# The recurrence's output with tokens on partitions, its squares summed along the free axis, and its turn by DMA

**Profiler page.** How to read it: one execution, slowest core, us unless ns; L and a number is a source line. 1 busy time by engine, 2 the same in 40 slices (tenths; PEclk the granted TensorE clock), 3 DMA queues, 4 the chain that set the end, 5 groups by cost and what they waited for, 6 DMA issues and landing times.

```text
span 1452.5 us, 25458 instructions; the slowest of 8 cores (1446.3 to 1452.5 us)
## 1 busy us (share of the span) xinstructions
PE 1420.3 (98%) x7858; PEld 669.8 (46%) x7858; DVE 805.1 (55%) x1230; ACT 664.3 (46%) x1204; POOL 608.2 (42%) x973
## 2 busy tenths in 40 slices
PE   4999999999999998999999999999999999999998
PEld 1545455455454544444444444444444444444443
DVE  3376665756557475536635645745644644654652
ACT  3886777776778574323313313413322323322322
POOL 3274554745546464425415414514424423422430
PEclk9999999999999999999999999999999999999999
DMA  9987666676755899660050061041033024013002
GB/s 193 192 145 179 139 172 143 156 158 131 181 127 150 165 195 176 208 193 15 1 174 30 1 159 44 2 131 58 15 95 95 15 62 128 15 59 102 30 1 87
DMA packets 126612, 156.96 MB, mean 108 GB/s; under 512 B 93712, under 2 KB 93840, under 8 KB 126480
## 3 DMA queue, kind: packets, MB, share of 16 engines
q1 hardware_dynamic: 117824, 124.40, 31.7%
q0 software_dynamic: 8656, 30.94, 12.5%
HBM read 124.90 MB, written 39.32 MB: 113 GB/s over the span
## 4 chain that ended last, share of the span: by engine, by line
PE 95%; DMA 3%; DVE 1%; issue 1%; POOL 0%; ACT 0%; SPq 0%; DVEq 0%; POOLq 0%; ACTq 0%
PE ps L742 41%; PE ps L752 21%; PE ps L621 15%; PE ps L731 7%; PE ps L652 4%; DMA xr<-x 2%; PE ps L703 1%; DMA wi<-w_in 1%; PE ps L713 1%; PE ps L642 1%; PE ps L631 1%; PE ps L673 1%; PE ps L692 0%; PE ps L685 0%; PE ps L662 0%
## 5 line engine op out<-in xcount | busy, mean ns | idle before, releaser
L742 PE MATMUL ps<-uT,wg 128*128 128x512 bf16 x1408 | 318.6, 380 | 3.9 <-DVE actT L1016 3.7
L742 PE MATMUL ps<-uT,wu 128*128 128x512 bf16 x1408 | 317.8, 379 | 0.0
L752 PE MATMUL ps<-wd,actT 128*128 128x512 bf16 x1408 | 306.5, 379 | 0.0
L621 PE MATMUL ps<-uT,wi 128*128 128x512 bf16 x1024 | 237.7, 382 | 0.9 <-DVE uT L921 0.9
L742 PEld LDWEIGHTS ps<-uT,wg 128*128 128x128 bf16 x1408 | 137.7, 98 | 170.2 <-issue 6.9
L752 PEld LDWEIGHTS ps<-wd,actT 128*128 128x128 bf16 x1408 | 137.7, 98 | 166.2
L742 PEld LDWEIGHTS ps<-uT,wu 128*128 128x128 bf16 x1408 | 137.4, 98 | 165.4 <-issue 0.7
L1139 POOL TENSOR_SCALAR R<-R,csts 128x512 f32<-128x512 f32 x176 | 164.2, 933 | 85.1 <-ACT R L894 84.3
L888 ACT ACTIVATE R<-ps 128x512 f32<-128x512 f32 x176 | 104.5, 593 | 205.8 <-DVE R L1006 143.4
L1016 DVE TENSOR_TENSOR actT<-ps,R 128x512 bf16<-128x512 f32 x176 | 120.2, 687 | 138.2 <-PE ps L742 102.7
L894 ACT ACTIVATE R<-R 128x512 f32<-128x512 f32 x176 | 109.2, 629 | 185.7 <-DVE R L1006 146.4
(11 more groups left out here) (119 smaller groups left out, 1526.8 us busy)
## 6 DMA issues: line engine op xcount, KB each, us to landing
xr<-x SPq DMA_DIRECT2D x34, 512.0 KB, 5.0
h_mid<-xr SPq DMA_DIRECT2D x32, 512.0 KB, 4.9
xa<-h_mid SPq DMA_DIRECT2D x32, 512.0 KB, 4.8
xr<-h_mid SPq DMA_DIRECT2D x32, 512.0 KB, 3.7
out<-xr SPq DMA_DIRECT2D x32, 512.0 KB, 2.7
xa<-x SPq DMA_DIRECT2D x30, 512.0 KB, 4.7
wi<-w_in POOLq DMA_DIRECT2D x11, 512.0 KB, 15.3
wg<-w_gate POOLq DMA_DIRECT2D x11, 512.0 KB, 18.2
```

The lines of the kernel that those rows point to most:

```text
L621: ins = mm(ps[bank[piece][0]][:, 0:T], lhsT=wt[:, kc, m * P:(m + 1) * P], rhs=uT[t % 2][:, kc, :], start=(kc == 0), stop=(kc == KC - 1))
L742: ins = mm(ps[bank[piece][0]][:, 0:T], lhsT=wbt[w][:, kc, m * P:(m + 1) * P], rhs=vT[:, kc, :], start=(kc == 0), stop=(kc == KC - 1))
L752: ins = mm(ps[bank[piece][0]][:, 0:512], lhsT=actT[:, c, s * P:(s + 1) * P], rhs=wbt[w][:, c % 4, :], start=(c == 0), stop=(c == NFC - 1))
```

**Timings so far.**

- median of three runs: 1454.24 us
- the profiled execution's own time: 1454.03 us
- its span (core 5, the slowest): 1452.5 us
- spans of the eight cores: 1446.3 to 1452.5 us
- TensorE busy, granted clock of the cores: 1420.3 us (98%), 0.995 to 0.998
- VectorE, ScalarE, GpSimd busy: 805.1, 664.3, 608.2 us
- TensorE busy in the stretch 0 to 40 us: 19.05 us
- TensorE busy in 125 to 210, 210 to 295 and 295 to 380 us: 85.00 us of each 85
- VectorE, ScalarE, GpSimd busy in 295 to 380 us: 49.55, 60.47, 36.21 us
- DMA share in 295 to 380 us and in 740 to 1100 us: 0.73 and 0.25
- TensorE's waits of the whole span: 15.8 (start), 4.2, 3.7, 0.9, 0.3, 0.2 us
- chain of waits that ended last: TensorE 95%, DMA 3%, VectorE 1%

**Reference program.**

```python
hq, hf, hi, hg, att = jnp.split(u @ w_in[l], ...)          # 512 each, att 768
o_hg = hgrn2_chunkwise(q_hg, k_hg, v_hg, log_f)            # 4 heads, DV = 128
o_hg = rmsnorm(o_hg, hg_norm_w[l]).reshape(B, S, 512)      # mean of squares over the 128 of a head
o_hg = (o_hg * jax.nn.silu(hg)).astype(h.dtype)
o_att = sliding_window_attention_with_sinks(aq, ak, av, sinks[l])
mix = jnp.concatenate([o_hg, o_att], axis=-1)
h = h + mix @ w_out[l]
v = rmsnorm(h, norm_ffn_w[l])
gate = causal_depthwise_conv(v @ w_gate[l], conv_w[l], conv_b[l])
h = h + (jax.nn.silu(gate) * (v @ w_up[l])) @ w_down[l]
return rmsnorm(h, final_norm_w)
```

**Change tried.** Scores are made with all 128 queries of a block in one matmul per head. The output matmuls swap their operands: queries and masked scores are stationary, state and values move, so that tokens come out on partitions. ScalarE's squares then are summed by VectorE along the free axis, four numbers per token, and GpSimd makes the inverse roots with a power, in place of TensorE's matmul with ones and ScalarE's logarithm and exponential. The gate's projection `g` also gives tokens on partitions, and GpSimd multiplies it with the norm's weight, apart from the chain (`gs`). VectorE scales with one instruction per head into `oh`, and `oh` is turned into `mixT` by a DMA transpose (`hx`), in the last two tiles by TensorE and ScalarE (`oh`, words `J`). The pieces stand at other places of the lists.

```diff
 FIRST "pe":
-T-4 T-3 T-2 T-1 f0 f1 v0 v1 q0 q1 f2 T0 T1 v2 f3 v3 j0 j1 j2 ak q2 j3 g0 g1 T2 g2 T3 g3 av q3
+T-4 T-3 T-2 T-1 f0 f1 v0 v1 q0 q1 f2 T0 T1 v2 f3 v3 j0 j1 j2 ak q2 j3 av g0 g1 T2 g2 T3 g3 q3
 PERIOD "pe":
-a00 u0 f0 s0 a01 f1 o0 v0 a10 u1 v1 s1 a11 v2 q0 p0 yp0 yp1 r0 q1 s2 a20 f2 f3 v3 o1 a21 y00 r1 q2
-p1 u2 j0 a30 j1 a31 s3 o2 u3 j2 r2 j3 p2 y01 y10 y11 o3 ak p3 r3 q3 g0 g1 g2 g3 y20 av y21
+a00 u0 f0 s0 a01 f1 o0 v0 a10 u1 v1 s1 a11 v2 q0 p0 yp0 yp1 q1 s2 a20 f2 f3 v3 o1 a21 y00 q2
+p1 u2 j0 a30 j1 a31 s3 o2 u3 j2 j3 p2 y01 y10 y11 o3 ak p3 q3 g0 g1 g2 g3 y20 av y21
 PERIOD "dve":
-s0 c0 u0 b0 b1 u1 s1 d0 yp0 q0 yp1 s2 q1 c1 m0 b2 b3 y00 d1 u2 m1 q2 s3 d2 fx u3 m2 y01 c2 y10 y11
-c3 d3 q3 av y20 m3 y21
+s0 c0 u0 b0 b1 u1 s1 d0 yp0 q0 r0 yp1 s2 q1 m0 c1 b2 b3 y00 r1 d1 u2 m1 q2 s3 r2 d2 fx u3 m2 y01 c2
+y10 y11 r3 c3 d3 m3 q3 av y20 y21
 PERIOD "pool":
-s0 x00 x01 b0 P0 s1 b1 s2 x10 x11 m0 x20 b2 P1 x21 m1 s3 b3 m2 x30 x31 m3
+s0 x00 x01 b0 h0 P0 s1 b1 s2 r0 x10 x11 h1 x20 b2 P1 x21 r1 h2 s3 b3 r2 h3 x30 x31 r3
 PERIOD "sp":
-t0 i0 l0 zp k0 w2 k1 k2 i1 l1 t1 l2 t2 l3 i2 i3 k3 t3 z0 w3 z1 z2 w4 w5
+t0 i0 l0 zp k0 h0 w2 k1 k2 i1 l1 h1 t1 h2 l2 t2 l3 i2 i3 k3 t3 h3 z0 w3 z1 z2 w4 w5
 LAST "pe":
-s0 a00 G0 o0 a01 u0 G1 s1 a10 u1 G2 a11 U0 G3 p0 U1 u2 r0 a20 yp0 U2 G4 p1 U3 G5 a21 I0 s2 o1 G6 yp1
-s3 a30 U4 I1 r1 a31 U5 p2 G7 y00 G8 U6 y01 o2 G9 r2 p3 G10 y10 I3 I2 y11 y20 o3 U7 U8 r3 U9 G11 U10
-U11 y21 y30 y31
+s0 a00 G0 o0 a01 u0 G1 s1 a10 u1 G2 a11 U0 G3 p0 U1 u2 a20 yp0 U2 G4 p1 U3 G5 a21 I0 s2 o1 G6 yp1
+s3 a30 U4 I1 a31 U5 p2 J0 G7 y00 G8 U6 y01 o2 G9 p3 J1 G10 y10 I3 I2 y11 J2 y20 o3 U7 U8 U9 G11 U10
+U11 J3 y21 y30 y31
...
 TensorE
+                elif kind == "g":
+                    t, s = key
...
+                    for kc in range(KC):
+                        wt = wi[2 + kc // 4][:].rearrange("p (a b) -> p a b", b=512)
+                        ins = mm(ps[bank[piece][0]][:, 0:512], lhsT=uT[t % 2][:, kc, s * P:(s + 1) * P], rhs=wt[:, kc % 4, :], ...)
...
                     for h in range(4):
-                        mm(ps[BANK_H1][:, h * 64:(h + 1) * 64], lhsT=k[:, h, c0:c0 + P], rhs=q[:, h, c0 + 64:c0 + P], ...)
-                    for h in range(4):
-                        ins = mm(ps[BANK_H1][:, 256 + h * 64:320 + h * 64], lhsT=k[:, h, c0:c0 + P], rhs=q[:, h, c0:c0 + 64], ...)
+                        ins = mm(ps[BANK_H1][:, h * P:(h + 1) * P], lhsT=k[:, h, c0:c0 + P], rhs=q[:, h, c0:c0 + P], ...)
...
-                        mm(ps[BANK_O][:, o0:o0 + P], lhsT=Sbf[s % 2][:, h, :], rhs=qtT[t % 2][:, h, c0:c0 + P], start=True, stop=False)
-                        mm(ps[BANK_O][:, o0 + 64:o0 + P], lhsT=v, rhs=Z[s % 2][:, 0, h, :], start=False, stop=False)
-                        ins = mm(ps[BANK_O][:, o0:o0 + 64], lhsT=v, rhs=Z[s % 2][:, 1, h, :], start=False, stop=True)
+                        mm(ps[BANK_O][:, o0:o0 + P], lhsT=qtT[t % 2][:, h, c0:c0 + P], rhs=Sbf[s % 2][:, h, :], start=True, stop=False)
+                        ins = mm(ps[BANK_O][:, o0:o0 + P], lhsT=Z[s % 2][:, h, :], rhs=v, start=False, stop=True)
...
-                elif kind == "h7":
-                    line.wait_ge(*ev("sq", *key))
-                    bank_wait(piece)
-                    mm(ps[BANK_H1][:, 0:512], lhsT=ones[:], rhs=sq[:], start=True, stop=True).then_inc(sems["ss"], 1)
...
+                elif kind == "oh":
...
+                    for c in range(4):
+                        ins = eng.transpose(out=pv[:, c, :], in_=oh[s % 2][:, c * P:(c + 1) * P], identity=ident[:])
...
                 elif kind == "out":
-                    line.wait_ge(*ev("mixa", t, s))
+                    line.wait_ge(*heads_turned(t, s))
...
 ScalarE
-                    act(out=sq[:], in_=ps[BANK_O][:], func=AF.Square).then_inc(sems["sq"], 1)
-                elif kind == "h7":
...
-                    act(out=rs[s % 2][:], in_=ps[BANK_H1][:], func=AF.Ln, scale=1.0 / P, bias=EPS).then_inc(sems["lnr"], 1)
-                    line.wait_ge(*ev("lnr", *key))
-                    act(out=rs[s % 2][:], in_=rs[s % 2][:], func=AF.Exp, scale=-0.5).then_inc(sems["rs"], 1)
+                    act(out=sqf[:], in_=ps[BANK_O][:].rearrange("p (h v) -> p h v", v=P), func=AF.Square).then_inc(sems["sq"], 1)
...
 VectorE
+                elif kind == "h7":
...
+                    eng.tensor_reduce(out=rss[:, s % 2, :], in_=sqf[:], axis=mybir.AxisListType.X, op=ALU.add).then_inc(sems["ss"], 1)
                 elif kind == "h9":
...
-                    stt(out=mixT[:, 0:4, cs], in0=ps[BANK_O][:].rearrange("p (h t) -> p h t", t=P), scalar=hgw, in1=rs[s % 2][:].rearrange("p (h t) -> p h t", t=P), op0=ALU.mult, op1=ALU.mult).then_inc(sems["mixa"], 1)
+                    for h in range(4):
+                        hs = slice(h * P, (h + 1) * P)
+                        ins = stt(out=oh[s % 2][:, hs], in0=ps[BANK_O][:, hs], scalar=rss[:, s % 2, h:h + 1], in1=gsil[:, s, hs], op0=ALU.mult, op1=ALU.mult)
+                    ins.then_inc(sems["mixa"], 1)
...
 GpSimd
-                    eng.tensor_tensor(out=rv, in0=rv, in1=gsil[:, :, s * P:(s + 1) * P], op=ALU.mult).then_inc(sems["rg"], 1)
+                elif kind == "gs":
...
+                    eng.tensor_tensor(out=gv, in0=gv, in1=hgw.unsqueeze(1).to_broadcast([P, 4, P]), op=ALU.mult).then_inc(sems["rg"], 1)
+                elif kind == "h7":
...
+                    eng.tensor_scalar(out=rv, in0=rv, scalar1=1.0 / P, scalar2=EPS, op0=ALU.mult, op1=ALU.add).then_inc(sems["sv"], 1)
+                    line.wait_ge(*ev("sv", *key))
+                    eng.tensor_tensor(out=rv, in0=rv, in1=nhalf.to_broadcast([P, 4]), op=ALU.pow).then_inc(sems["rs"], 1)
...
 SyncE
+                elif kind == "hx":
+                    t, s = key
+                    line.wait_ge(*ev("mixa", t, s))
+                    if t > 0:
+                        line.wait_ge(*ev("ho", t - 1, s, 1))
+                    signal(eng.dma_start_transpose(out=mixT[:, 0:4, s * P:(s + 1) * P], in_=oh[s % 2][:]), piece)
```

More of the change, by code:

```diff
@@ L25 @@
 C_LBL = 0
-C_HGW = 8
+C_HGW = 238
 C_SINK = 9
@@ L32 @@
 C_BV = 110
-NCST = 238
-W_IN_FM = [512, 1024, 1536, 0]
+NCST = 366
+W_IN_FM = [512, 1536, 0]
+W_IN_HG = 1024
 W_IN_HI = 2048
@@ L54 @@
     "dve": """
-c-4 c-3 c-2 c-1 T-3 T-1 b0 b1 c0 c1 q0 q1 b2 b3 fx q2 c2 c3 q3 av
+c-4 c-3 c-2 c-1 T-3 T-1 b0 b1 c0 c1 q0 q1 b2 b3 fx q2 av c2 c3 q3
 """,
@@ L95 @@
     "act": """
-s0 n0 n1 a00 f0 v0 a01 a10 o0 s1 a11 e0 f1 v1 r0 f2 a20 s2 v2 v3 e1 a21 f3 a30 o1 n2 j0 r1 a31 j1 ak
-I0 e2 s3 n3 I1 o2 j2 e3 r2 I2 o3 j3 r3 g0 g1 g2 I3 g3 fx
+s0 n0 n1 a00 f0 v0 a01 a10 o0 s1 a11 e0 f1 v1 f2 a20 s2 v2 v3 e1 a21 f3 a30 o1 n2 j0 a31 j1 ak
+I0 J0 e2 s3 I1 n3 o2 J1 j2 e3 I2 J2 o3 j3 g0 g1 g2 I3 J3 g3 fx
 """,
     "dve": """
-s0 u0 c0 b0 c1 yp0 s1 yp1 d0 u1 d1 b1 b2 s2 m0 u2 q0 s3 b3 q1 m1 c2 q2 c3 y00 q3 d2 m2 y01 y10 y11
-av fx u3 d3 m3 y20 y21
+s0 u0 c0 b0 c1 yp0 s1 yp1 d0 u1 d1 r0 b1 b2 s2 m0 u2 q0 s3 b3 r1 q1 m1 c2 q2 c3 y00 q3 r2 d2 m2 y01
+y10 y11 av r3 fx u3 d3 m3 y20 y21
 """,
     "pool": """
-s0 x00 s1 x01 b0 x10 x11 s2 m0 b1 x20 x21 s3 b2 m1 b3 x30 m2 Wg0 x31 Wu0 m3 Wg1 Wu1 Wg2 Wu2 Wg3 Wu3
-Wg4 Wu4 Wg5 Wu5 Wg6
+s0 x00 s1 x01 h0 b0 x10 x11 r0 s2 b1 h1 x20 x21 s3 b2 r1 h2 b3 x30 r2 h3 Wg0 x31 Wu0 r3 Wg1 Wu1 Wg2 Wu2
+Wg3 Wu3 Wg4 Wu4 Wg5 Wu5 Wg6
 """,
@@ L169 @@
     "act": {
-        "na": ("sqr",), "ot": ("ote",), "final": ("fsq",), "f": ("fA", "fC"), "e": ("kt", "eb"), "fx": ("fx",), "g": ("gsil",), "j": ("aq",), "v": ("vt",),
-        "ak": ("akc", "ak"), "h1": ("sbf",), "h3": ("sq",), "h7": ("lnr", "rs"), "a1": ("ex0", "ex1"), "gate": ("gb",), "silu": ("sl",),
+        "na": ("sqr",), "ot": ("ote",), "oh": ("ohe",), "final": ("fsq",), "f": ("fA", "fC"), "e": ("kt", "eb"), "fx": ("fx",), "g": ("gsil",), "j": ("aq",), "v": ("vt",),
+        "ak": ("akc", "ak"), "h1": ("sbf",), "h3": ("sq",), "a1": ("ex0", "ex1"), "gate": ("gb",), "silu": ("sl",),
     },
@@ L174 @@
         "nc": ("ubf",), "final_c": ("fin",), "b": ("zs", "fD", "md"), "fx": ("fe", "lc"), "q": ("qt",), "av": ("vcar", "av"),
-        "h1": ("z1",), "h2": ("st",), "h9": ("mixa",), "a4": ("dn0", "dn1", "dr", "oa0", "oa1"), "out": ("hadd",),
+        "h1": ("z1",), "h2": ("st",), "h7": ("ss",), "h9": ("mixa",), "a4": ("dn0", "dn1", "dr", "oa0", "oa1"), "out": ("hadd",),
         "conv": ("cv1", "cv2"), "prod": ("act",), "down_ev": ("dadd",),
     },
-    "pool": {"b": ("sub", "kx"), "h1": ("sp",), "h9": ("rg",), "ax": ("pm0", "pm1"), "gate": ("gh", "gc", "ca")},
+    "pool": {"b": ("sub", "kx"), "h1": ("sp",), "h7": ("sv", "rs"), "gs": ("rg",), "ax": ("pm0", "pm1"), "gate": ("gh", "gc", "ca")},
     "sp": {},
@@ L224, in piece_of @@
         return ("kt", t + 1, n)
+    if kind == "h":
+        return ("gs" if engine == "pool" else "hx", t, n)
     if kind == "n":
@@ L316, in make_plan @@
     words += [(w, NST - 1) for w in LAST[engine].split()]
-    plan = [piece_of(w, t) for w, t in words]
+    plan = [piece_of(w, t, engine) for w, t in words]
```

(80 more changed lines are left out.)

49 lines of the change are left out of this document (22 added, 27 removed), and 10 rows, old and new, of tables (WB_AFTER, place, wb_place).

**Effect.** Change in run time: +0.91%.

The changed kernel takes 1467.87 us (median) where the kernel before takes 1454.24 us: the ratio is 1.0091, with a 95% interval of 1.0078 to 1.0103, so it is some 13 us slower. I forecast 1446.5 us, faster, in a range up to 1454; the time lies outside.

What follows compares the result with a forecast made beforehand. TensorE was taken to bound the kernel where the change acts; 7.0 + 3.2 - 1.8 = 8.4 us saved gave 1445.8 us, and with one more microsecond for small waits it forecast 1446.5 us, range 1441.5 to 1454.

Steps and rivals of the forecast that it cites:

- TensorE bounds the kernel, so its stream decides.: In the first half's steady stretches TensorE is busy 85.00 us of each 85, so the time moves with its stream.
- The matmul with ones, 7.0 us: In TensorE's stream, the matmul with ones leaves: 0.22 us each, over 32 blocks a saving of 7.0 us.
- The scores, 3.2 us: On TensorE, eight score matmuls of 64 columns (0.33 us) become four of 128 (0.23 us); 32 blocks save 3.2 us.
- The transposes of the last two tiles, 1.8 us: TensorE gains four transposes in each of eight blocks, at 0.23 us for four: a cost of 1.8 us.
- VectorE has room at 49.55 us of 85.: VectorE gains a reduction and three instructions, some 1.2 us a block, off the path, being busy 49.55 us of 85.
- GpSimd trades one product for another.: On GpSimd, off the path, one product replaces another; no time was put on it.
- The output projection stands far enough behind to cover 4.2 us of landing.: An output projection mostly stands far enough behind its block's scaling to cover 4.2 us of DMA transpose landing.
- One more microsecond on small waits.: One microsecond added for small waits, at the first gate pieces, needing both weight halves at once, or in the last tile.
- The other side: Long chain in fixed orders frees output bank or mixT late; TensorE waits 0.6 us in 32 blocks: 1465 us, slower 0.07.

**Why the prediction was wrong.**

**The main cause of the measured outcome.** The change makes each block's recurrence output ready later, with the reduction and four scalings on VectorE and a turn behind them, and it puts new pieces into the fixed lists of VectorE, GpSimd and ScalarE ahead of pieces that TensorE waits for. The kernel became 13 us slower (ratio 1.0091). With the turns left out in all tiles it took 1458.9 us (1.0034), with VectorE's reduction and three of its four scalings left out 1460.9 us (1.0043), and with both left out 1453.6 us (0.9999): together they make up the 13 us, though not the gain that was forecast on top. They are not separate, as VectorE's work also delays the turn. The largest single part is the turn in the last two tiles: leaving it out besides the early ones ended the first half of the span 9.1 us earlier, of 17.9 us lost there. Its eight sets of four transposes account for only about 1.8 us by an estimate from their 0.23 us each; most of the rest is waiting, such as 3.4 us in which ScalarE's copy stood behind MLP pieces that were themselves waiting for VectorE, and matmuls at a lower clock behind the wait (eight took 3.22 us instead of 1.89). That part of the account is read from the trace, it was not isolated piece by piece.

**The step that failed.** The prediction put the whole new chain at nothing: VectorE's work and the turns by DMA were held to have room, and the turn in the last two tiles was priced at TensorE's transposes alone. Only one microsecond stood for small waits. The runs put the 13 us there, and the paragraphs below take the terms one by one.

**"TensorE bounds the kernel, so its stream decides."** Right as a reading of before, and the wrong measure for the change. TensorE had no waits in the steady tiles, but that was a schedule that just fitted, not room. One step of it: the query projection's bank came free just in time; the 0.22 us that the matmul with ones left free were turned into a wait, and the distance over that place, from the two output projections to the query projection, grew from 3.67 to 3.90 us.

**The matmul with ones, 7.0 us.** The size is right where nothing else is late: with GpSimd's product moved, the same distance fell to 3.46 us, 0.21 us less than before. With the turns and VectorE's extra work out as well, a steady tile took 0.87 us less than before, and it has four blocks.

**The scores, 3.2 us.** Mis-sized: this term is nearly nothing. Eight matmuls of 64 columns took 0.33 us to the next piece's start (315.98 to 316.31) and the four of 128 columns take 0.32 us (339.01 to 339.33, core 0 after):

```profile
339.01 0.39 PE L682 MATMUL ps<-qtT,ktT 128*128 128x128 bf16 x4
339.33 0.39 PE L716 MATMUL ps<-aqT,akT 64*128 64x512 bf16 x2
```

I had taken 0.23 us from four matmuls of the same shape (314.02 to 314.25), behind which another kind of piece followed. A distance belongs to a pair of pieces. The sum of the prediction also has a slip: 1445.8 us and one more microsecond are 1446.8 us, not 1446.5.

**The transposes of the last two tiles, 1.8 us.** The size is right for TensorE's stream, 0.23 us for four:

```profile
546.53 0.39 PE L743 MATMUL ps<-ident,oh 128*128 128x128 bf16 x4
546.76 1.89 PE L763 MATMUL ps<-uT,wg 128*128 128x512 bf16 x8
```

What was put at nothing is the copy on ScalarE between the turn and the output projection. The projections of the last tile waited 1.5 and 3.4 us around it, and leaving this turn out was worth 9.1 us at the end of the first half. This is the largest of the terms that failed.

**"VectorE has room at 49.55 us of 85."** This failed almost as badly. VectorE's busy time rose by 29 us over the span and is still only 57%. But the reduction (0.68 us) and the four scalings (1.13 us for the one of 0.74 before) stand in one ordered list with the evictions. Leaving the reduction and three of the scalings out gave 7.9 us at the end of the first half, part of it because the output could be turned earlier.

**"GpSimd trades one product for another."** Wrong about the amount: the two instructions that make the inverse roots were left out of it, a power of 1.05 us and a multiply-and-add of some 0.2 us in each block, and GpSimd's busy time rose from 608.2 to 646.6 us. They stand in the chain between the reduction and the scalings. And wrong about the place. The old product stood behind the state's scaling of the next block, the new one ahead of it. Moving the word of a tile's first block behind it brought back 6 us in the changed kernel (1.0091 to 1.0049) and 3 us with the turns and VectorE's extra work left out (0.9999 to 0.9978). So the parts overlap, and must not be added up.

**"The output projection stands far enough behind to cover 4.2 us of landing."** False for the first block of a tile, where I had not looked. There 3.75 us lie between issue and projection in a steady tile, and the landing took 2.5 to 7.1 us. With the turns by DMA left out, the first half ended 3.5 us earlier. The Trainium skill, page "VectorE: DVE Perf Modes", section "The three transpose paths", gives 390 ns for a 128×128 bf16 block turned by TensorE and 1309 ns by DMA, and so points the same way: the DMA takes longer. The trace agrees in that order: four such blocks in one DMA took a median of 4.0 us to land, and four by TensorE 0.23 us of its stream, but then a copy on another engine.

**"One more microsecond on small waits."** The first gate pieces, which now need two weight tiles at once, did wait in the changed kernel, 0.8 to 1.5 us on three cores. The last tile, put under the same microsecond, is where the most was lost.

**The other side** was named with the right mechanism, a long chain in fixed orders that comes too late, at 1465 us against 1467.9 measured. That the number is so near is luck: it was 0.6 us in each of 32 blocks, and the measured loss is uneven, 5.5 us by the end of the first tile, 1.4 us in the next four and 11.0 us in the last three. I gave it 7% since I priced the chain by busy shares and not by following one block through the three lists.

**What stays open.** With the turns, VectorE's extra work and GpSimd's place taken out, 3 us were gained where 7.0 us of matmuls with ones had gone. The missing 4 us lie mostly in the first tile: the steady tiles gained what the ones had taken, 0.87 us each, but the first tile's last two output projections started 3.2 us later than before. TensorE still showed about 3 us of waits of 0.4 to 1.1 us that the kernel before lacks, and most of these stand there. In some executions of the kernels with parts left out a core waited 7.6 to 10.2 us for the input weights at the gate's first piece. What the first tile's waits come from was not isolated, nor was the split between VectorE's queue and the later turn.

**What to carry to other kernels.**

When the bounding engine has no waits at all and every engine runs a fixed list, price a change by following one block through each list: when is its result ready, when is it needed, and what stood just behind the new instruction. An instruction on an engine that is half idle still costs its full length to the piece behind it, if that piece frees a bank. Look at the tightest instance (here the first block of each tile, and the last tile), not at the typical one, and leave room for a DMA's slowest landing.

**What the runs showed of the hardware.**

A small edit of the order, one 1.09 us instruction on GpSimd that moved behind another in each of six tiles, was worth 0.42% of the time, some 6 us. A wait of 3.39 us on TensorE was followed by 3.4 us at a mean granted clock of 0.59, and the eight matmuls behind it took 1.3 us longer than elsewhere. A DMA transpose of a 128x512 bf16 block of the recurrence's output landed after 2.5 us in one place and 7.1 us in another of the same run. And GpSimd's power of four numbers per partition took 1.05 us, hardly less than its product of 512 (1.09 us).
